# Down products of the experts as three one-pass products of high and low parts, with the low parts of the weights made by GpSimd

## The chip, the cores and the metric

The kernel runs on one core of a Trainium2 chip. The metric is the device time of one execution in microseconds; a kernel's time is the median of its runs.

## The reference, cut to what matters

The program is one inference step of a two-layer decoder trunk over 576 tokens (512 of a prompt, 64 of eight samples) of 1024 values. Each layer mixes tokens and then applies a feed-forward part; in the second layer that part is a mixture of eight SwiGLU experts, two for each token. Only this mixture is touched:

```python
def swiglu(h, w_gu, w_dn):
    g, u = jnp.split(h @ w_gu, 2, axis=-1)
    return (jax.nn.silu(g) * u) @ w_dn

for e in range(N_EXPERTS):          # 8 experts, D_FF_E = 1408, float32
    out = out + comb[..., e:e + 1] * swiglu(h, w_gu[e], w_dn[e])
```

`w_gu[e]` is 1024 x 2816 (the up weights) and `w_dn[e]` 1408 x 1024 (the down weights), all float32.

## The kernel before

The program is written with an explicit instruction stream for each engine and semaphores between them. The tokens are sorted by expert and cut into tasks of up to 128 rows (`CH`) of one expert; with these inputs there are 12 tasks, which a loop on every engine (`Fori(0, T)`) works off. A task takes its expert's weights in six chunks (`NEC`): an up chunk is 1024 x 512 (the last 1024 x 256) and a down chunk 256 x 1024 (the last 128 x 1024).

**SP** issues all weight loads (`load_up`, L455, and the down loads of L484 to L488). There are three slots for up weights (`WR`, 4096 columns each) and two for down weights (the halves of `CA`, "carena"). SP's queue is in order: a load that waits for its slot holds up the loads behind it. It alternates: up chunk c+2, then down chunk c, which may be issued when down product c-2 is done (`e_down`).

**ACT** makes the high part of each up chunk, a copy rounded to the fp32r type, in two halves (`up_split_high`, L789) into one of two buffers ("mixed_high", "h_high"). It then applies silu (L817) and copies the transposed hidden rows from PSUM (`turn_out`, L803).

**DVE** makes the low part, raw minus high, over the raw weights in their slot (`up_split_low`, L1231; its line in the trace is L1237), multiplies silu by the other half of the up product (L1255), splits the next task's rows (`x_split_low`, L1240) and copies the task's result from PSUM (L1259).

**PE** runs, in program order (L1633 to L1643), `up(c)`, `turn_hidden(c-1)`, `down(c-2)`; at a task's end the transposition of the last hidden chunk, `turn_rows` for the next task, and `down(4)`, `down(5)`. An up product is three one-pass products (high x high, high x low, low x high), 24 matmuls for a chunk. A down product uses the raw float32 operands (`ehT` and `CA`), two 512-column matmuls for each 128 rows of weights; the trace shows each of them as two.

**POOL** (GpSimd) only moves rows in the loop: it loads the next task's tokens (`xg`, L548) and stores the result (L551). After the loop it gathers the results and adds the last bias rows (L571).

Of the kernel before, what the change touches and what calls it, by code (L numbers as in the profile page):

```python
# [110 lines left out]
def program(nc, a):  # L111
# [3 lines left out]
    with ctx:  # L115
# [6 lines left out]
        def in_place_of_next(name, width):  # L122
            with nc.sbuf_tensor(name, [P, width], F32R) as t:
                return t

        H = sb("h", KD * TOK)
        MHI = in_place_of_next("mixed_high", KD * TOK)
# [11 lines left out]
        KVZ = sb("kvz", 4 * TOK)  # L139
        GHI = in_place_of_next("hidden_high", 4 * TOK)  # L140
# [4 lines left out]
        PA = sb("parena", 5632)  # L145
        BIAS = sb("bias", NH * SEQ)
        PAR_ = sb("par", DEPTH * NPAR + 2 * KD)
# [68 lines left out]
        up_low = WHI, WMID, WLO  # L216
        ehT = PA[:, 3 * D:3 * D + 512].rearrange("p (s k n) -> p s k n", s=2, k=2)
        esil = PA[:, 3584:4096].rearrange("p (s n) -> p s n", s=2)
# [6 lines left out]
        xf = H[:, 0:2048].rearrange("p (s n) -> p s n", s=2)  # L225
        lnrow = H[:, 2048:4096].rearrange("p (s n) -> p s n", s=2)
        rstd = lambda t, r: SM[0:r, 2 * (t % 2):2 * (t % 2) + 1]
# [40 lines left out]
        w_loaded = [ctx.enter_context(nc.semaphore(f"w_loaded{i}")) for i in range(3)]  # L268
        d_loaded = [ctx.enter_context(nc.semaphore(f"d_loaded{i}")) for i in range(2)]
        kc_spread = ev("kc_spread")  # L270
# [96 lines left out]
        def _(sp):  # L367
# [97 lines left out]


            load_up(None, 0, None)
            load_up(None, 1, None)
            sp.wait_ge(z_full, ZI["ht4"] + 1)
            for i in range(2):  # L470
                sp.dma_start(lnrow[:, i, :], a["ln_rows"][i:i + 1, :].broadcast_to([P, D])).then_inc(lnrow_in, 16)
            sp.wait_ge(task_ready, 1)
            T = sp.value_load(TASK[0:1, 2 * NT:2 * NT + 1], min_val=1, max_val=NT)
            sp.wait_ge(x_loaded, 16)
            with sp.Fori(0, T) as t:
                e = sp.value_load(TASK[0:1, bass.ds(t, 1)], min_val=0, max_val=NE - 1)
                e_next = sp.value_load(TASK[0:1, bass.ds(t + 1, 1)], min_val=0, max_val=NE - 1)
                for c in range(NEC):
                    if c + 2 < NEC:
                        load_up(e, c + 2, t)  # L480
                    else:
                        load_up(e_next, c + 2 - NEC, t + 1)
                    k = c
                    sp.wait_ge(e_down, t * NEC + (c + 1))  # L484
                    src = a["moe_dn"][bass.ds(e, 1), c] if c < NEC - 1 else a["moe_dn_last"][bass.ds(e, 1)]
                    kk = 2 if c < NEC - 1 else 1
                    sp.dma_start(CA[:, (k % 2) * 2048:(k % 2) * 2048 + kk * D],
                                 src.rearrange("a p n -> (a p) n")).then_inc(d_loaded[k % 2], 16)  # L488
            for t in range(5):
# [10 lines left out]
        def _(pool):  # L500
# [64 lines left out]
            for t in range(5):  # L565
                r = P if t < 4 else NS
                if t < 3:
                    pool.wait_ge(var_ready, t + 1)
                    gather(t + 2)
                pool.wait_ge(gained, t + 1)  # L570
                done(nc.gpsimd.tensor_tensor(xf[0:r, t % 2, :], xf[0:r, t % 2, :], lnrow[0:r, 1, :], ALU.add), fin_ready)  # L571

        @block.scalar
        def _(act):
# [225 lines left out]
            with act.Fori(0, T) as t:  # L800
                loop = in_order(act, act_loop)

                def turn_out(c):  # L803
                    k = 2 if c < NEC - 1 else 1
                    act.wait_ge(eT_full, t * NEC + (c + 1))
                    act.wait_ge(e_down, t * NEC + (c + 1))
                    loop(nc.scalar.activation(ehT[:, c % 2, 0:k, :],
                                                     PS[:, 4 + c % 2, 0:k * P].rearrange("p (k n) -> p k n", k=k), ACT.Copy), eT_ready, t * NEC)

                for c in range(NEC):  # L810
                    w = 256 if c < NEC - 1 else P
                    act.wait_ge(e_full, t * NEC + (c + 3))
                    up_split_high(t if c + 1 < NEC else t + 1, (c + 1) % NEC)
                    act.wait_ge(e_full, t * NEC + (c + 4))
                    if c >= 2:
                        act.wait_ge(e_hid, t * NEC + (c - 1))
                    loop(nc.scalar.activation(esil[:, c % 2, 0:w], PS[:, 2 + c % 2, 0:w], ACT.Silu), e_silu, t * NEC)  # L817
                    if c > 0:
                        turn_out(c - 1)
                turn_out(NEC - 1)  # L820
                act.wait_ge(x_turned, t + 2)
# [12 lines left out]
        def _(dve):  # L834
# [412 lines left out]
            with dve.Fori(0, T) as t:  # L1247
                loop = in_order(dve, dve_loop)
                for c in range(NEC):
                    n = 256 if c < NEC - 1 else P  # L1250
                    up_split_low(t if c + 1 < NEC else t + 1, (c + 1) % NEC)
                    dve.wait_ge(e_silu, t * NEC + (c + 1))
                    if c >= 2:
                        dve.wait_ge(eT_full, t * NEC + (c - 1))
                    loop(V.tensor_tensor(ehid[:, c % 2, 0:n], esil[:, c % 2, 0:n], PS[:, 2 + c % 2, n:2 * n], ALU.mult), e_hid, t * NEC)  # L1255
                x_split_low(t + 1)
                dve.wait_ge(e_down, t * NEC + (NEC + 2))
# [34 lines left out]
        def _(pe):  # L1292
# [307 lines left out]
            with pe.Fori(0, T) as t:  # L1600
# [20 lines left out]
                def down(c):  # L1621
                    k_ = c
                    pe.wait_ge(d_loaded[k_ % 2], t * (16 * NEC // 2) + 16 * (k_ // 2 + 1))
# [3 lines left out]
                    for k in range(2 if c < NEC - 1 else 1):  # L1627
                        for n in range(2):
                            at = (k_ % 2) * 2048 + k * D + n * 512
                            last = M(PS[:, 6 + n, :], ehT[:, c % 2, k, :], CA[:, at:at + 512], start=(c == 0 and k == 0), stop=(c == NEC - 1))  # L1630
                    last.then_inc(e_down, 1)
# [69 lines left out]
def layout(v):  # L1701
# [25 lines left out]
    out["moe_gu_last"] = np.stack([rows(gate_up(w, NEC - 1, P)).reshape(P, -1) for w in mg])  # L1727
    out["moe_dn"] = np.stack([np.stack([rows(w[256 * c:256 * (c + 1)]).reshape(P, -1) for c in range(NEC - 1)]) for w in md])
    out["moe_dn_last"] = np.stack([rows(w[256 * (NEC - 1):]).reshape(P, -1) for w in md])
    out["w_router"] = rows(v["moe_w_router"][0])  # L1730
# [60 lines left out]
```

## Time and profile before

| | |
|---|---|
| time, median of 3 runs | 2127.87 us (2126.4 to 2128.36) |
| profiled execution | 2130.53 us, span 2129.0 us |
| PE busy | 1901.0 us, 89% of the span |
| DVE, ACT, POOL busy | 1121.8, 778.5, 69.0 us |
| mean granted TensorE clock | 0.945 |
| expert loop, about | 1425 to 2067 us of the span |

PE's busy share says which engine works most, not that it works at its peak, and it is an average over stages with different limits. The expert loop is the last long stage; its twelve tasks repeat one pattern, so what a change in it is worth is read from one task and multiplied.

### The profile page before, as it was taken

To read this page: it belongs to the slowest core of one execution; us is meant where nothing else is said; L and a number is where in the kernel's file an instruction comes from. 1 tells how busy PE (TensorE), PEld (TensorE's weight loads), DVE (VectorE), ACT (ScalarE), POOL (GpSimd) and SP (SyncE) were. 2 spreads that over 40 slices of the span, in tenths; PEclk is the share of its full clock that TensorE was granted. 3 is DMA by queue.
4 is the path that set the end of the run, shared out by engine and by line. 5 is a ranking of instruction groups with operands and counts; after the bars stand their busy time and mean duration, and the time that the engine had idled before them with its cause. 6 is when DMAs were issued, how large, how long until landed. Compare 5 with 4: busy or idle time off the path is not lost.

```text
span 2129.0 us, 25885 instructions
## 1 busy us (share of the span) xinstructions
PE 1901.0 (89%) x9617; PEld 1475.5 (69%) x9617; DVE 1121.8 (53%) x1984; ACT 778.5 (37%) x1110; POOL 69.0 (3%) x80
## 2 busy tenths in 40 slices
PE   6999789979999999989988899749999999999970
PEld 4777555769999999967765558536666666666650
DVE  2684567444544544437746663335555555555546
ACT  3012455332121121130135452345555555555531
POOL 0000000000000000000000000020000000000003
PEclk9999799999999999999999899859999999999995
DMA  6331001011222222053210000158888888888863
GB/s 237 119 96 60 21 20 40 30 50 60 80 80 80 92 85 82 21 168 117 69 60 20 31 30 26 79 202 327 347 345 346 348 346 346 345 347 342 348 276 125
DMA packets 69404, 332.29 MB, mean 156 GB/s; under 512 B 15682, under 2 KB 28802, under 8 KB 50562
## 3 DMA queue, kind: packets, MB, share of 16 engines
q1 hardware_dynamic: 60498, 303.11, 37.9%
q0 software_dynamic: 7088, 24.43, 3.2%
q10 hardware_dynamic: 1728, 3.54, 0.4%
q8 instruction: 58, 0.95, 0.2%
q14 instruction: 32, 0.26, 0.0%
HBM read 312.26 MB, written 22.85 MB: 157 GB/s over the span
## 4 chain that ended last, share of the span: by engine, by line
PE 77%; DVE 9%; DMA 6%; issue 3%; ACT 3%; POOL 1%; SPq 0%; DVEq 0%; ACTq 0%; POOLq 0%
PE ps L1524 24%; PE ps L1317 15%; PE ps L1612 13%; PE ps L1630 7%; DMA w<-in_moe_gu 5%; PE ps L1477 3%; PE ps L1430 3%; PE ps L1459 2%; PE ps L1329 2%; PE ps L1361 2%; DVE w_middle L1237 1%; PE ps L1475 1%; ACT mixed_high L795 1%; DVE parena L852 1%; PE ps L1442 1%
## 5 line engine op out<-in xcount | busy, mean ns | idle before, releaser
L1317 PE MATMUL ps<-h,w 128*128 128x288 f32 x1024 | 253.1, 410 | 15.7 <-ACT h L604 15.7
L1317 PEld LDWEIGHTS ps<-h,w 128*128 128x128 f32 x1024 | 196.4, 192 | 71.6 <-issue 17.1
L1630 PE MATMUL ps<-carena,parena 128*128 128x512 f32 x528 | 237.2, 593 | 0.2 <-DMA carena<-in_moe_dn_last 0.2
L1612 PE MATMUL ps<-mixed_high,hidden_low 128*128 128x512 f32 x576 | 199.4, 417 | 6.3 <-DVE hidden_low L1242 6.3
L685 ACT ACTIVATE w_high<-w 128x1024 fp32r<-128x1024 f32 x82 | 87.0, 1061 | 265.0 <-PE ps L1524 263.8
L795 ACT ACTIVATE mixed_high<-w 128x2048 fp32r<-128x2048 f32 x74 | 137.6, 1907 | 91.1 <-DMA w<-in_moe_gu 88.9
L1612 PE MATMUL ps<-h_high,hidden_low 128*128 128x512 f32 (+1 forms) x576 | 170.6, 374 | 0.0
L1524 PE MATMUL ps<-h_high,w_high 128*128 128x288 f32 x704 | 151.8, 297 | 14.4 <-DVE h_low L1118 14.4
L1630 PEld LDWEIGHTS ps<-carena,parena 128*128 128x128 f32 x528 | 95.2, 190 | 98.7 <-issue 94.1
L1524 PE MATMUL ps<-h_low,w_high 128*128 128x288 f32 x704 | 151.2, 296 | 0.0
L1524 PE MATMUL ps<-h_high,w_low 128*128 128x288 f32 x704 | 151.0, 296 | 0.0
L1612 PEld LDWEIGHTS ps<-mixed_high,hidden_low 128*128 128x128 f32 x576 | 109.6, 190 | 37.3 <-issue 12.2
L1524 PE MATMUL ps<-hidden_low,w_high 128*128 128x288 f32 x608 | 129.9, 294 | 0.0
L696 ACT ACTIVATE parena<-ps 128x512 f32<-128x512 f32 (+4 forms) x136 | 69.8, 513 | 162.7 <-PE ps L1459 76.1
L890 DVE SCALAR_TENSOR_TENSOR x<-uext,par,x 128x512 f32<-128x512 f32 x240 | 124.4, 518 | 8.6
L795 ACT ACTIVATE h_high<-w 128x2048 fp32r<-128x2048 f32 (+1 forms) x72 | 113.3, 1620 | 38.6 <-DMA w<-in_moe_gu 25.7
L1524 PEld LDWEIGHTS ps<-h_high,w_high 128*128 128x128 f32 x704 | 113.8, 190 | 15.7 <-issue 14.2
L1612 PEld LDWEIGHTS ps<-h_high,hidden_low 128*128 128x128 f32 x576 | 102.6, 188 | 22.8 <-issue 5.7
L1127 DVE TENSOR_TENSOR parena<-parena,ps 128x576 f32<-128x576 f32 x22 | 16.6, 754 | 189.6 <-PE ps L1524 189.6
L1524 PEld LDWEIGHTS ps<-h_low,w_high 128*128 128x128 f32 x704 | 114.0, 190 | 0.0
L1524 PEld LDWEIGHTS ps<-h_high,w_low 128*128 128x128 f32 x704 | 113.8, 189 | 0.0
L1022 DVE TENSOR_TENSOR w_low<-w,w_high 128x1024 fp32r<-128x1024 f32 x82 | 100.5, 1225 | 10.3 <-ACT w_high L685 8.1
(305 smaller groups left out, 3189.7 us busy)
## 6 DMA issues: line engine op xcount, KB each, us to landing
w<-in_moe_gu SPq DMA_DIRECT2D x62, 2048.0 KB, 9.1
carena<-in_moe_dn SPq DMA_DIRECT2D x60, 1024.0 KB, 4.9
w<-in_split_w SPq DMA_DIRECT2D x82, 512.0 KB, 3.6
w<-in_w_in SPq DMA_DIRECT2D x8, 2048.0 KB, 10.5
w<-in_moe_gu_last SPq DMA_DIRECT2D x12, 1024.0 KB, 6.7
parena<-sorted_rows POOLq DMA_DIRECT2D x13, 512.0 KB, 8.6
carena<-in_moe_dn_last SPq DMA_DIRECT2D x12, 512.0 KB, 4.8
expert_rows<-parena POOLq DMA_DIRECT2D x12, 512.0 KB, 4.2
```

The costliest lines, as they stand in the source:

```text
L685: done(nc.scalar.activation(piece_parts[p % 4][0], piece_raw[p % 4], ACT.Copy), w_high)
L696: ins = nc.scalar.activation(dst, src, ACT.Copy)
L795: nc.scalar.activation(up_high[c % 2][:, half], WR[k_ % 3][:, half], ACT.Copy).then_inc(up_high_ready, 1)
L890: ins = V.scalar_tensor_tensor(out=out_, in0=src(k), scalar=par("cw", l, c * CW + k), in1=out_, op0=ALU.mult, op1=ALU.add)
L1022: done(V.tensor_tensor(lo, piece_raw[p % 4], hi.bitcast(F32), ALU.subtract), w_low)
L1317: last = M(PS[0:rows, b + n, 0:HALF], w, act_[:, cols], start=(i == 0), stop=(i == len(steps) - 1))
L1329: last = M(PS[:, b + n, 0:HALF], mean[:, :], sq_[:, k % 2, cols], start=(k == 0), stop=(k == K - 1))
L1430: M(ps[:, 0:(i + 1) * P], qz[:, g, j, cols], kvz[:, 2 - 2 * w, 0:(i + 1) * P], start=True, stop=True).then_inc(s_full, 1)
L1477: last = M(ps, vg[:, part, w * P:(w + 1) * P], p_, start=False, stop=(w == 1 and part == i))
L1524: last = M(PS[:, b + n, 0:HALF], w, act_[:, cols], start=(i == j == 0), stop=(i == len(steps) - 1 and j == 2))
L1612: last = M(PS[:, 2 + c % 2, 0:n], x_[:, k, :], w[:, k, :], start=(k == j == 0), stop=(k == KD - 1 and j == 2))
L1630: last = M(PS[:, 6 + n, :], ehT[:, c % 2, k, :], CA[:, at:at + 512], start=(c == 0 and k == 0), stop=(c == NEC - 1))
```

## The change

Down products become three one-pass products like the up products. For each 128 rows of a down chunk PE multiplies high hidden by high weights, high hidden by low weights and low hidden by high weights, 12 matmuls of 512 columns for a full chunk instead of the 4 float32 matmuls. What makes the parts:

- ACT copies each down chunk to a high part (`down_split_high`), into one of two buffers in the place of `H`.
- GpSimd subtracts it from the raw chunk, in place (128 x 2048, the last 128 x 1024).
- ACT's `turn_out` now writes the high part of the hidden rows, and DVE subtracts it from PSUM for the low part (`hidden_low`).

Raw down weights get four slots, the halves of `CA` and `BIAS`. SP issues the loads in another order, with three up chunks and three down chunks ahead of a task instead of two up chunks. The last layer norm's rows move from `H` to `UE` and `VG`. The last down chunk is padded in DRAM, and only its first 1024 columns are loaded.

```diff
+        DN_FREE = [3 - NEC, 4 - NEC, 2 - NEC, 0, 1, 5 - NEC]
+        DOWN = [(0, 0), (1, 0), (2, 0), (0, 1), (1, 1), (3, 0)]
+        dn_raw = [t[:, 2048 * i:2048 * (i + 1)] for t in (CA, BIAS) for i in range(2)]
+        dn_low = [t[:, 2048 * i:2048 * (i + 1)] for t in (GHI, DLB) for i in range(2)]
+        dn_high = [DHI[:, 2048 * i:2048 * (i + 1)] for i in range(2)]
...
+            def load_down(e, c, t):
+                slot, nth = DOWN[c]
...
+                if t is not None:
+                    sp.wait_ge(e_down, t * NEC + (DN_FREE[c] + 1 + 2))
+                sp.dma_start(dn_raw[slot][:, 0:dn_wide(c)], src.rearrange("a p n -> (a p) n")[:, 0:dn_wide(c)]).then_inc(d_loaded[slot], 16)
...
+            load_up(None, 2, None)
+            load_down(None, 0, None)
+            load_down(None, 1, None)
             sp.wait_ge(z_full, ZI["ht4"] + 1)
+            sp.wait_ge(xd_zero, 32)
+            load_down(None, 2, None)
...
-                for c in range(NEC):
-                    if c + 2 < NEC:
-                        load_up(e, c + 2, t)
-                    else:
-                        load_up(e_next, c + 2 - NEC, t + 1)
...
+                load_up(e, 3, t)
+                load_up(e, 4, t)
+                load_down(e, 5, t)
+                load_up(e, 5, t)
+                load_down(e, 3, t)
+                load_up(e_next, 0, t + 1)
+                load_down(e, 4, t)
+                load_up(e_next, 1, t + 1)
+                load_up(e_next, 2, t + 1)
+                load_down(e_next, 0, t + 1)
+                load_down(e_next, 2, t + 1)
+                load_down(e_next, 1, t + 1)
...
+                for c in range(NEC):
+                    raw, low, high = (w[:, 0:dn_wide(c)] for w in (dn_raw[DOWN[c][0]], dn_low[DOWN[c][0]], dn_high[c % 2]))
+                    pool.wait_ge(dn_high_ready, t * NEC + (c + 1))
+                    nc.gpsimd.tensor_tensor(low, raw, high.bitcast(F32), ALU.subtract).then_inc(dn_low_ready, 1)
...
+                def down_split_high(c):
+                    slot, nth = DOWN[c]
+                    per_task = 32 if slot < 2 else 16
+                    act.wait_ge(d_loaded[slot], t * per_task + 16 * (nth + 1))
+                    act.wait_ge(e_down, t * NEC + (c + 1))
+                    nc.scalar.activation(dn_high[c % 2][:, 0:dn_wide(c)], dn_raw[slot][:, 0:dn_wide(c)], ACT.Copy).then_inc(dn_high_ready, 1)
...
                     up_split_high(t if c + 1 < NEC else t + 1, (c + 1) % NEC)
+                    if c > 0:
+                        down_split_high(c - 1)
...
+                def hidden_low(c):
+                    k = 2 if c < NEC - 1 else 1
+                    hi, lo = (part[:, c % 2, 0:k, :] for part in eh_parts)
+                    dve.wait_ge(eT_high_ready, t * NEC + (c + 1))
+                    loop(V.tensor_tensor(lo, PS[:, 4 + c % 2, 0:k * P].rearrange("p (k n) -> p k n", k=k), hi.bitcast(F32), ALU.subtract), eT_ready, t * NEC)
...
+                    pe.wait_ge(dn_low_ready, t * NEC + (c + 1))
...
+                        for j, (h_, w) in enumerate(((h_hi, w_hi), (h_hi, w_lo), (h_lo, w_hi))):
+                            for n in range(2):
+                                at = k * D + n * 512
+                                last = M(PS[:, 6 + n, :], h_, w[:, at:at + 512], start=(c == k == j == 0),
+                                         stop=(c == NEC - 1 and k == last_k and j == 2))
```

On ACT, these rows stand in the loop's body before the change for chunks 1 and 2 (w0 to w2 are the slots of up weights, "parena" takes silu and the turned hidden rows):

```order
L795 ACTIVATE mixed_high<-w0 128x2048 x2
L814 REGISTER_ALU
L817 ACTIVATE parena<-ps 128x256
L106 REGISTER_ALU
L807 ACTIVATE parena<-ps 128x256
L795 ACTIVATE h_high<-w1 128x2048 x2
L814 REGISTER_ALU
L817 ACTIVATE parena<-ps 128x256
L807 ACTIVATE parena<-ps 128x256
```

And on ACT at the same place after the change (`down_high` is the new buffer):

```order
L824 ACTIVATE mixed_high<-w0 128x2048 x2
L842 REGISTER_ALU
L844 ACTIVATE down_high<-carena 128x2048
L852 REGISTER_ALU
L855 ACTIVATE parena<-ps 128x256
L106 REGISTER_ALU
L836 ACTIVATE hidden_low<-ps 128x256
L824 ACTIVATE h_high<-w1 128x2048 x2
L844 ACTIVATE down_high<-carena 128x2048
L852 REGISTER_ALU
L855 ACTIVATE parena<-ps 128x256
L836 ACTIVATE hidden_low<-ps 128x256
```

A copy of a down chunk now stands between the copies of the up chunk and the silu, and the turned rows go to another buffer (in "hidden_low").

On POOL, this is the loop's body before the change, from the load of the next task's tokens to the store of the result:

```order
L548 DMA parena<-sorted_rows 128x1024
L549 REGISTER_ALU
L550 ISA
L550 TENSOR_LOAD task
L550 ISA x2
L551 ISA
L551 DMA expert_rows<-parena 128x1024
```

And on POOL the same place after the change, down to its third subtraction ("hidden_high" is the low part in the place of "carena", `down_low` that in the place of "bias"):

```order
L573 DMA parena<-sorted_rows 128x1024
L576 ISA
L577 ISA
L577 TENSOR_TENSOR hidden_high<-carena,down_high 128x2048
L576 REGISTER_ALU
L577 TENSOR_TENSOR hidden_high<-carena,down_high 128x2048
L576 REGISTER_ALU
L577 TENSOR_TENSOR down_low<-bias,down_high 128x2048
```

Six subtractions, five of 128 x 2048 and one of 128 x 1024, now stand between the load of the tokens and the store of the result.

## Rows read from the trace of the kernel before

**Rows 1.** Busy time by engine, 100 us within the loop; clock, DMA share, GB/s last

```profile
1600.00:1700.00 100.00, 98.35 (x389) 66.34 (x388) 54.01 (x38) 52.30 (x52) 1.60 (x3) 1.00 0.87 349
```

**Rows 2.** The page's DMA issues: stores of a task's result

```profile
expert_rows<-parena POOLq DMA_DIRECT2D x12, 512.0 KB, 4.2
```

**Rows 3.** Chain that ended last, one task: start us, us, what

```profile
1635.00 0.33 PE ps L1618
1635.33 0.87 PE ps L1595 x8
1636.21 5.15 PE ps L1630 x12
1641.36 11.23 PE ps L1612 x48
1652.59 0.22 PE ps L1618 x2
...
1658.65 3.44 PE ps L1630 x8
...
1687.96 0.33 PE ps L1618
```

**Rows 4.** Groups by line and shape, 1430 to 2060 us: busy us, mean ns, idle before

```profile
L795 ACT ACTIVATE mixed_high<-w 128x2048 fp32r<-128x2048 f32 x72 | 133.9, 1907 | 90.3 <-DMA w<-in_moe_gu 88.9
...
L1237 DVE TENSOR_TENSOR w_middle<-w,mixed_high 128x2048 fp32r<-128x2048 f32 x24 | 53.9, 2289 | 65.7 <-ACT mixed_high L795 65.7
...
L1237 DVE TENSOR_TENSOR w_high<-w,h_high 128x1024 fp32r<-128x1024 f32 x24 | 28.3, 1222 | 3.0 <-ACT h_high L795 1.8
...
L1255 DVE TENSOR_TENSOR parena<-parena,ps 128x256 f32<-128x256 f32 x60 | 25.0, 416 | 54.4 <-ACT parena L817 54.4
L795 ACT ACTIVATE h_high<-w 128x1024 fp32r<-128x1024 f32 x24 | 24.1, 1050 | 12.8 <-DMA w<-in_moe_gu_last 12.8
L807 ACT ACTIVATE parena<-ps 128x256 f32<-128x256 f32 x60 | 23.1, 385 | 1.9
```

**Rows 5.** Timeline of the end, DVE and POOL: start us, us, operation

```profile
2079.20 2.60 DVE L1277 SCALAR_TENSOR_TENSOR qarena<-x,kvz,qarena 128x1024 f32<-128x1024 f32 x2 [12.10 <-DMA x<-expert_rows,slot]
...
2091.07 4.79 DVE L1277 SCALAR_TENSOR_TENSOR qarena<-x,kvz,qarena 128x1024 f32<-128x1024 f32 x2
2091.13 2.34 POOL L571 TENSOR_TENSOR h<-h 128x1024 f32<-128x1024 f32 x1 [4.49 <-DVE h L1268]
...
2116.09 1.22 DVE L1268 TENSOR_TENSOR h<-h 128x1024 f32<-128x1024 f32 x1
...
2117.46 2.34 POOL L571 TENSOR_TENSOR h<-h 128x1024 f32<-128x1024 f32 x1 [6.44 <-DVE h L1268]
2117.48 3.39 DVE L1268 TENSOR_TENSOR h<-h 64x1024 f32<-64x1024 f32 x1 [0.17 <-ACT h L831]
```

**Rows 6.** Timeline of DVE around a POOL memset at 879.83 us

```profile
879.97 0.75 DVE L1127 TENSOR_TENSOR parena<-parena,ps 128x576 f32<-128x576 f32 x1 [8.24 <-PE ps L1524]
880.76 3.76 DVE L1129 CAST hidden_high<-parena 128x576 fp32r<-128x576 f32 x1
```

**Rows 7.** Timeline of DVE, the first low part after a task's end

```profile
1643.15 4.49 DVE L1237 TENSOR_TENSOR w_low<-w,h_high 128x2048 fp32r<-128x2048 f32 x2 [0.53 <-ACT h_high L795]
```

**Rows 8.** Busy time, clock, DMA share and GB/s of two short stretches of the loop

```profile
1440.00:1445.00 5.00, 5.00 (x24) 3.99 (x23) 1.87 (x3) 2.97 (x3) 0.00 (x0) 1.00 1.01 426
1670.00:1672.00 2.00, 2.00 (x8) 1.15 (x7) 1.88 (x3) 1.75 (x2) 0.00 (x0) 1.00 0.00 0
```

**Rows 9.** Busy time and granted clock, 1 us each, around a gap of PE

```profile
298.00:299.00 1.00, 0.00 (x0) 0.00 (x0) 0.93 (x3) 0.00 (x0) 0.00 (x0) 1.00 0.00 0
299.00:300.00 1.00, 0.80 (x6) 0.71 (x7) 0.66 (x4) 0.02 (x1) 0.00 (x0) 1.00 0.00 0
...
301.00:302.00 1.00, 1.00 (x7) 0.99 (x6) 0.32 (x1) 0.67 (x3) 0.00 (x0) 0.50 0.00 0
```

More of the change, by code:

```diff
@@ L216, in program @@
         up_low = WHI, WMID, WLO
-        ehT = PA[:, 3 * D:3 * D + 512].rearrange("p (s k n) -> p s k n", s=2, k=2)
+        DN_FREE = [3 - NEC, 4 - NEC, 2 - NEC, 0, 1, 5 - NEC]
[3 more added lines that the diff above has]
+        dn_high = [DHI[:, 2048 * i:2048 * (i + 1)] for i in range(2)]
+        dn_wide = lambda c: 2 * D if c < NEC - 1 else D
+        eh_parts = [t.rearrange("p (s k n) -> p s k n", s=2, k=2) for t in (GLO[:, 3 * D:3 * D + 512], MHI[:, 4096:4608])]
         esil = PA[:, 3584:4096].rearrange("p (s n) -> p s n", s=2)
@@ L268, in program @@
         w_loaded = [ctx.enter_context(nc.semaphore(f"w_loaded{i}")) for i in range(3)]
-        d_loaded = [ctx.enter_context(nc.semaphore(f"d_loaded{i}")) for i in range(2)]
+        d_loaded = [ctx.enter_context(nc.semaphore(f"d_loaded{i}")) for i in range(4)]
+        dn_high_ready, dn_low_ready, eT_high_ready = (ctx.enter_context(nc.semaphore(n)) for n in ("dn_high_ready", "dn_low_ready", "eT_high_ready"))
         kc_spread = ev("kc_spread")
@@ L806, in turn_out @@
                     act.wait_ge(e_down, t * NEC + (c + 1))
-                    loop(nc.scalar.activation(ehT[:, c % 2, 0:k, :],
-                                                     PS[:, 4 + c % 2, 0:k * P].rearrange("p (k n) -> p k n", k=k), ACT.Copy), eT_ready, t * NEC)
+                    loop(nc.scalar.activation(eh_parts[0][:, c % 2, 0:k, :],
+                                                     PS[:, 4 + c % 2, 0:k * P].rearrange("p (k n) -> p k n", k=k), ACT.Copy), eT_high_ready, t * NEC)
+                def down_split_high(c):
[4 more added lines that the diff above has]
+                    nc.scalar.activation(dn_high[c % 2][:, 0:dn_wide(c)], dn_raw[slot][:, 0:dn_wide(c)], ACT.Copy).then_inc(dn_high_ready, 1)
                 for c in range(NEC):
@@ L1255, in _ @@
                     loop(V.tensor_tensor(ehid[:, c % 2, 0:n], esil[:, c % 2, 0:n], PS[:, 2 + c % 2, n:2 * n], ALU.mult), e_hid, t * NEC)
+                    if c > 0:
+                        hidden_low(c - 1)
+                hidden_low(NEC - 1)
                 x_split_low(t + 1)
@@ L1626, in down @@
                         pe.wait_ge(e_yout, t + 1)
[L1627 to L1630, printed above, removed]
+                    last_k = 1 if c < NEC - 1 else 0
+                    for k in range(last_k + 1):
+                        h_hi, h_lo = (part[:, c % 2, k, :] for part in eh_parts)
+                        for j, (h_, w) in enumerate(((h_hi, w_hi), (h_hi, w_lo), (h_lo, w_hi))):
[3 more added lines that the diff above has]
+                                         stop=(c == NEC - 1 and k == last_k and j == 2))
                     last.then_inc(e_down, 1)
@@ L1727, in layout @@
     out["moe_gu_last"] = np.stack([rows(gate_up(w, NEC - 1, P)).reshape(P, -1) for w in mg])
-    out["moe_dn"] = np.stack([np.stack([rows(w[256 * c:256 * (c + 1)]).reshape(P, -1) for c in range(NEC - 1)]) for w in md])
-    out["moe_dn_last"] = np.stack([rows(w[256 * (NEC - 1):]).reshape(P, -1) for w in md])
+    tail = np.zeros((256 * NEC - DFE, D), np.float32)
+    out["moe_dn"] = np.stack([np.stack([rows(w[256 * c:256 * (c + 1)]).reshape(P, -1) for c in range(NEC)])
+                              for w in (np.concatenate([w, tail]) for w in md)])
     out["w_router"] = rows(v["moe_w_router"][0])
```

25 lines of the change are left out of this document (12 added, 13 removed).

## The prediction

> **What bounds the kernel now.** I read the busy time in stretches first. In the expert loop PE is busy 98% of the time at full clock, DVE 54%, ACT 52%, POOL 2%, and the transfers run at 349 GB/s [rows 1]. Twelve results are stored, so there are twelve tasks [rows 2]. The chain that ended last, followed through one task, runs over PE from the transposition of the last hidden chunk to the same one a task later: 1635.00 to 1687.96, a period of 52.96 us [rows 3]. Its pieces give PE's own work: two up chunks take 11.23 us, one 5.62; a full down chunk 3.44; a chunk and a half 5.15; a transposition of a hidden chunk 0.22; the turned rows 0.87. With half an up chunk for the last (2.8): 5 x 5.62 + 2.8 + 5.5 x 3.44 + 5 x 0.22 + 0.33 + 0.87 = 52.1 us. PE waits 0.9 us in a task, so PE is the bound, and its down products are 18.9 us of it.
>
> **What the change removes.** 24 up matmuls of 512 columns take 5.62 us, so one takes 0.234 us. A full down chunk becomes 12 of these, 2.81 us instead of 3.44, and 5.5 chunks save 5.5 x 0.63 = 3.5 us. PE's work falls to 48.6 us in a task, 41.6 us less over twelve. That is all the change can save while PE is the bound.
>
> **What it adds.** ACT: five copies of 2048 columns at 1.91 us and one of 1024 at 1.05 [rows 4], 10.6 us in a task. At 52.3% of 52.96 us it has 27.7 us of work, and with this 38.3, below 48.6: hidden behind PE, though in order ahead of silu. DVE: five `hidden_low` at 0.42 us, the price of the product of the same 128 x 256 shape [rows 4], and a shorter one, 2.4 us, to 31 us. The float32 copy of the hidden rows (0.385 us [rows 4]) stays, only its target changes. POOL: the trace has no 2048-column subtraction on POOL. The nearest row is its 1024-column addition with two inputs in SBUF, 2.34 us [rows 5]. Twice that is 4.68; twice the time by which it holds DVE up (2.19, below) is 4.38. I take 4.5 between them, and 2.2 for the short chunk: 5 x 4.5 + 2.2 = 24.7 us in a task. Taken alone, each engine stays below PE.
>
> The GPSIMD page of the Trainium skill (GPSIMD Engine Reference, "3.1 Elementwise — side-by-side cycle accounting") has 4497 ns for a 2048-element float32 addition; by it the sum would be the same.
>
> **They can't be taken alone.** At the end of the program POOL's additions overlap DVE's operations. Two `SCALAR_TENSOR_TENSOR` of DVE take 2.60 us by themselves and 4.79 when a POOL addition of 2.34 us starts beside them, 2.19 more. DVE's multiplication takes 1.22 us by itself and 3.39 beside such an addition, 2.17 more, though it has fewer partitions to do [rows 5]. POOL's own 2.34 us does not grow. So DVE stood still for nearly the whole of POOL's operation. All these have two tensors from SBUF. A POOL memset holds up a DVE cast in the same way (3.76 us for 576 columns), but not a DVE subtraction that reads PSUM (0.75 us, just ahead of it) [rows 6].
>
> The Trainium skill says the same as a rule (SBUF — State Buffer, "Who interferes with whom"): a VectorE operation with two SBUF inputs and a GpSimd operation that reads SBUF shut each other out, and whichever issues second waits for the whole of the first. These rows agree, 2.17 to 2.19 of 2.34 us. By the rule the change loses; if the two ran side by side, as its cost on each engine alone would have it, it would gain.
>
> DVE's low parts of the up weights (L1237) have two SBUF inputs, raw and high. In a task they take 10 x 2.289 + 2 x 1.222 = 25.3 us [rows 4]. POOL's new subtractions also have two, 24.7 us. Together they are 50.0 us that must stand one behind the other; at the 18 handovers some 0.05 to 0.15 us of start-up may overlap (3.39 is 0.17 less than 1.22 + 2.34), so 49.5 us. The pair alone now asks for more than PE's 48.6.
>
> **Where neither can run.** Both sit behind a loop of waits at a task's end, so the pair idles too. From the start of the last transposition (1635.00 [rows 3]) DVE does not begin the next low part before 1643.15 [rows 7], 8.15 us later: it must copy the result from PSUM behind the last down product, and is in order. With 4.22 instead of 5.15 us for the last one and a half down chunks it is 7.2. Ahead of it lies the product that the transposition waits for, 0.3 us. In these 7.5 us POOL has one short low part left, 2.2 us (its full chunk 4 came between the two halves of the next up chunk's low part and is what the transposition then waits for). The pair idles 5.3 us. Then DVE takes up chunk 1 of the new task, 4.6 us, to 11.8 us behind the transposition. The next low part needs ACT's high half, 1.91 us [rows 4], which overwrites a buffer that up chunk 0 reads; that ends at 0.33 + 0.87 + 4.22 + 5.62 = 11.0, silu is 0.4 more, so 13.3. The pair idles 1.5 us again: POOL's first chunk comes only behind that copy on ACT. Elsewhere one of the two always has a request waiting.
>
> **The sum.** 49.5 + 5.3 + 1.5 = 56.3 us for a task, against 52.96: 3.3 more, 40 us over twelve. At the ends: down chunk 2 now loads while the tokens are scattered, 1 MB at 426 GB/s [rows 8], 2.5 us at most, and some 3 MB more are in flight when the last task ends; I take 1 us each. Against the profiled execution, 2130.5 + 40 + 2 = 2172.5; the median of the runs is 2.7 us (0.12%) below that execution, so **2170 us**.
>
> Bounds for a task: with POOL at 4.38 (24.1 us) and 2 us saved at handovers the pair needs 47.4; without the second idle stretch, 52.7 us, level with now. With POOL at 4.68 it needs 51.1 and 57.9 with the idle time. PE would wait some 8 us in a task, and a gap of about 2 us on PE was followed by the granted clock's fall from 2.4 to 1.2 GHz (1.00 to 0.50) [rows 9]; I take 3.4 us at half clock behind such a gap, an estimate above the 2 us that these rows show: 1.7 us more if it delays the end of up chunk 0, so 59.6.
>
> **The loads.** A task moves 11.5 MB of up and 5.8 MB of down weights and 1.05 MB of rows, 18.4 MB. Stretches of the loop run at 426 GB/s and others stand at 0, because the next load waits for its slot [rows 8]; at 426 a task's bytes need 43 us, below everything above. The new order brings the loads forward, and what it could save is part of PE's 0.9 us of waiting. It costs only issues on SP, off the path.
>
> **Rivals.** (a) *The down products gain what PE saves* (ends on the other side). POOL's operations would have to hold DVE up for less of their time than those at the end of the program do, as when they begin while DVE reads PSUM or waits. DVE has 48.6 - 25.3 = 23 us in a task in which it isn't at the low parts. The period would be PE's 48.6 and about 1.2 us of wait at the end of a task, 49.8: 38 us less, with 2 at the ends **2092 us**. The point that decides is POOL's hold for a full chunk: at 3.9 us the sum is level (24.8 + 5.5 x 3.9 + 6.8 = 53.0), and at 3.1 the pair no longer bounds. For it speaks only that POOL's spans are rough; against it, the lengths of DVE's own.
>
> (b) *POOL always goes first and PE's clock falls*: low parts wait twice, PE's gaps grow, 59.6 us, +80: **2210 us**.
>
> (c) *It comes out level*: handovers cheap and the idle stretches filled, 52.7 to 53.3 us, within 4 us of **2128**.
>
> (d) *The transfers are the bound and the change does nothing*: were 349 GB/s a ceiling, a task's bytes would need 52.6 us, so also **2128**, if the pair did not hold it. Against it stand the 426 GB/s and the idle stretch of rows 8. The Trainium skill gives about 358 GB/s for each core (HBM Reference, "Specifications (TRN2)"), 51.3 us as an estimate, 2108 us without the blocking; the 426 here is above it.
>
> **Numbers.** The forecast has 0.73, (a) 0.13, (b) 0.07, (c) and (d) together 0.07. A measurement here can tell 0.2%, about 4 us. Faster 0.13, within 0.2% 0.07, slower 0.80. The forecast alone lies between 53.4 and 59.3 us for a task, 2134 to 2206 us. Widened to take in (b), the range is 2132 to 2212 us, and what it leaves out is (a), (c) and (d), 0.20.
>
> **What will show it.** Right: the spans of L1276 (DVE's low parts) get a second cluster several us above 2.29, each beside a POOL L577 of about 4.5; period 55 to 58 between result stores; PE idle 6 to 9 us in a task, the largest part ahead of the last L1667, released by DVE; a full down chunk 2.8 us. Wrong: L1276 stays at 2.29 beside a running L577; or L577 is much shorter than 4.4; or PE waits for weights.

## The result and the profile after

The changed kernel takes 2180.96 us (median of 4 runs, 2179.47 to 2186.03), beside 2128.11 us (2126.4 to 2132.81) for the kernel before in the same comparison: a ratio of 1.0234, 95% interval 1.0214 to 1.0255, slower by 2.3%. The forecast was 2170 us, with a range of 2132 to 2212. The profiled execution took 2182.29 us, span 2180.4, against 2130.53 before: 51.8 us more.

The page, engines' busy time and the chain that ended last, by engine and by line:

```profile
PE 1900.9 (87%) x9881; PEld 1549.5 (71%) x9881; DVE 1288.5 (59%) x2056; ACT 896.3 (41%) x1182; POOL 451.0 (21%) x152
...
PE 59%; POOL 15%; issue 10%; DVE 9%; DMA 4%; ACT 2%; POOLq 1%; DVEq 0%; ACTq 0%; SPq 0%
```

PE is as busy in sum as before (1900.9 us against 1901.0), although it has less to do. The loop says why. The first row below answers to [rows 1], the second is exactly ten tasks (columns as there, the granted clock third from the end):

```profile
1600.00:1700.00 100.00, 91.11 (x393) 72.74 (x394) 75.13 (x44) 67.81 (x57) 58.84 (x16) 0.96 0.84 332
1552.00:2120.00 568.00, 515.27 (x2281) 413.24 (x2279) 427.55 (x260) 376.60 (x327) 326.27 (x80) 0.95 0.83 323
```

PE now stands idle for 8.9 of 100 us, where it was 1.65, and its clock is below full. DVE's busy time rose by 21 of 100 us, and only some 4 of that is new work (2.4 us a task). The result stores give the period, here with POOL's subtractions (L577) of one task between two stores (timeline of POOL: start us, us, operation, in brackets idle before and releaser):

```profile
1495.19 0.58 POOL L580 DMA_DIRECT2D expert_rows<-parena  x1 [8.91 <-issue]
...
1608.14 0.58 POOL L580 DMA_DIRECT2D expert_rows<-parena  x1 [4.75 <-issue]
...
1617.29 5.33 POOL L577 TENSOR_TENSOR hidden_high<-carena,down_high 128x2048 fp32r<-128x2048 f32 x1 [2.73 <-ACT down_high L844]
1625.34 6.15 POOL L577 TENSOR_TENSOR hidden_high<-carena,down_high 128x2048 fp32r<-128x2048 f32 x1 [2.71 <-ACT down_high L844]
1631.57 6.53 POOL L577 TENSOR_TENSOR down_low<-bias,down_high 128x2048 fp32r<-128x2048 f32 x1
1638.05 6.62 POOL L577 TENSOR_TENSOR hidden_high<-carena,down_high 128x2048 fp32r<-128x2048 f32 x1
1651.48 5.26 POOL L577 TENSOR_TENSOR hidden_high<-carena,down_high 128x2048 fp32r<-128x2048 f32 x1 [6.81 <-ACT down_high L844]
1656.69 2.41 POOL L577 TENSOR_TENSOR down_low<-bias,down_high 128x1024 fp32r<-128x1024 f32 x1
1665.40 0.58 POOL L580 DMA_DIRECT2D expert_rows<-parena  x1 [6.31 <-issue]
...
1721.17 0.58 POOL L580 DMA_DIRECT2D expert_rows<-parena  x1 [4.75 <-issue]
...
2120.03 0.58 POOL L580 DMA_DIRECT2D expert_rows<-parena  x1 [6.35 <-issue]
```

The mean period is (2120.03 - 1495.19) / 11 = 56.80 us; the kernel before has 53.04 by the same rows of its trace (1484.97 to 2068.44). Tasks come in two lengths, 57.26 us (1608.14 to 1665.40) and 55.77 (1665.40 to 1721.17); the last took 58.39. DVE's side of the same task:

```profile
1613.63 4.49 DVE L1276 TENSOR_TENSOR w_high<-w,mixed_high 128x2048 fp32r<-128x2048 f32 x2 [1.49 <-ACT mixed_high L824]
...
1621.68 5.29 DVE L1276 TENSOR_TENSOR w_middle<-w,h_high 128x2048 fp32r<-128x2048 f32 x2 [2.76 <-ACT h_high L824]
...
1627.92 12.32 DVE L1276 TENSOR_TENSOR w_low<-w,mixed_high 128x2048 fp32r<-128x2048 f32 x2 [0.16 <-ACT mixed_high L824]
...
1641.16 5.72 DVE L1276 TENSOR_TENSOR w_high<-w,h_high 128x1024 fp32r<-128x1024 f32 x2
...
1647.83 4.49 DVE L1276 TENSOR_TENSOR w_middle<-w,mixed_high 128x2048 fp32r<-128x2048 f32 x2 [0.16 <-ACT mixed_high L824]
...
1664.59 4.49 DVE L1276 TENSOR_TENSOR w_low<-w,h_high 128x2048 fp32r<-128x2048 f32 x2 [0.53 <-DVE parena L1308]
```

Two halves of a low part take 4.49 us when POOL is quiet or begins behind them, as in [rows 7], and 12.32 when three of POOL's subtractions stand around them. Laid beside each other, the two lists have one of the pair at work at a time: where two spans overlap, the later one ends about one operation's length behind the end of the earlier. Over the loop, one group of low parts is long and another keeps its length (groups by line, 1480 to 2125 us):

```profile
L1276 DVE TENSOR_TENSOR w_low<-w,mixed_high 128x2048 fp32r<-128x2048 f32 x22 | 131.2, 6004 | 6.1 <-ACT mixed_high L824 5.9
...
L1276 DVE TENSOR_TENSOR w_low<-w,h_high 128x2048 fp32r<-128x2048 f32 x22 | 49.4, 2289 | 5.9 <-DVE parena L1308 5.9
```

PE's waits in those ten tasks (line waited at, releaser: us in total, times, longest) and the granted clock around two of them:

```profile
PE ps L1661 <- DVE w_low L1276: 28.9, 10, 2.9
PE ps L1682 <- POOL hidden_high L577: 21.0, 11, 2.2
```

```profile
1641.00:1642.00 1.00, 1.00 (x4) 0.75 (x3) 0.88 (x2) 0.00 (x0) 1.00 (x1) 0.50 0.10 41
...
1643.00:1644.00 1.00, 1.00 (x3) 0.78 (x3) 1.00 (x1) 0.00 (x0) 1.00 (x1) 0.50 0.00 0
...
1658.00:1659.00 1.00, 1.00 (x4) 0.81 (x3) 0.00 (x0) 0.99 (x2) 1.00 (x1) 0.50 1.00 426
...
1661.00:1662.00 1.00, 1.00 (x6) 0.82 (x5) 0.00 (x0) 0.98 (x2) 0.00 (x0) 0.95 0.93 393
```

PE waits twice in a task: 2.9 us in the middle of up chunk 4 for DVE's low part, and 2.0 us ahead of down chunk 4 for POOL's. In these ten tasks the granted clock falls from 2.4 to 1.2 GHz sixteen times, for 3.4 us each (read in stretches of 1 us): behind every one of the ten gaps in up chunk 4, and behind six of the ten ahead of down chunk 4.

### The profile page after: what moved, and what is told of

It reads as the page before. It is cut to its first block, busy times and chain, and to the rows that moved or that the text cites. A ratio compares the mean times of both kernels' runs of the same rounds, so it can differ in the third digit from the quotient of the medians.

```text
span 2180.4 us, 26884 instructions
## 1 busy us (share of the span) xinstructions
PE 1900.9 (87%) x9881; PEld 1549.5 (71%) x9881; DVE 1288.5 (59%) x2056; ACT 896.3 (41%) x1182; POOL 451.0 (21%) x152
## 4 chain that ended last, share of the span: by engine, by line
PE 59%; POOL 15%; issue 10%; DVE 9%; DMA 4%; ACT 2%; POOLq 1%; DVEq 0%; ACTq 0%; SPq 0%
PE ps L1573 23%; PE ps L1366 15%; POOL hidden_high L577 12%; PE ps L1526 3%; PE ps L1682 3%; PE ps L1479 3%; POOL down_low L577 2%; DMA expert_rows<-parena 2%; PE ps L1508 2%; PE ps L1378 2%; PE ps L1410 2%; PE ps L1524 1%; PE ps L1661 1%; DVE x L1041 1%; DVE parena L891 1%
## 5 line engine op out<-in xcount | busy, mean ns | idle before, releaser
L577 POOL TENSOR_TENSOR hidden_high<-carena,down_high 128x2048 fp32r<-128x2048 f32 x48 | 276.2, 5755 | 164.0 <-ACT down_high L844 164.0
L1661 PE MATMUL ps<-mixed_high,hidden_low 128*128 128x512 f32 x576 | 205.6, 427 | 41.1 <-DVE w_low L1276 34.8
L1661 PEld LDWEIGHTS ps<-mixed_high,hidden_low 128*128 128x128 f32 x576 | 117.3, 204 | 74.7 <-DVE w_low L1276 40.0
L1661 PE MATMUL ps<-h_high,hidden_low 128*128 128x512 f32 (+1 forms) x576 | 161.2, 358 | 0.2 <-DVE w_middle L1276 0.2
L548 POOL MEMSET qarena<- 128x5120 f32 x1 | 4.4, 4380 | 741.0 <-PE ps L1573 741.0
L1276 DVE TENSOR_TENSOR w_low<-w,mixed_high 128x2048 fp32r<-128x2048 f32 x24 | 143.4, 6015 | 6.4 <-ACT mixed_high L824 6.2
```

What stands on the lines that cost most here:

```text
L577: nc.gpsimd.tensor_tensor(low, raw, high.bitcast(F32), ALU.subtract).then_inc(dn_low_ready, 1)
L1276: V.tensor_tensor(up_low[k_ % 3][:, half], WR[k_ % 3][:, half], up_high[c % 2][:, half].bitcast(F32), ALU.subtract).then_inc(up_low_ready, 1)
L1661: last = M(PS[:, 2 + c % 2, 0:n], x_[:, k, :], w[:, k, :], start=(k == j == 0), stop=(k == KD - 1 and j == 2))
```

## The experiments

**Theory.** POOL's subtractions and DVE's low parts exclude each other, so that the pair's time and its idle stretches set the period. **Rivals.** What costs is something else that came with the change: POOL's time by itself (its result is late), the loads and slots, or the added work on ACT and PE. Line numbers in an experiment's rows are a few off those of the changed kernel; the operands say which operation it is. All diffs are against the changed kernel.

| run | us | the kernel before: its median, or the ratio to it with 95% interval | period, us |
|---|---|---|---|
| e1 no low parts of down weights | 2080.18 (one run) | 2129.95 | 48.5 |
| e2 POOL writes only | 2098.43 (one run) | 2129.95 | 50.45 |
| e3 POOL subtracts twice | 2439.77 (one run) | 2129.95 | 78.65 |
| e4 low parts on DVE | 2096.95 | 0.9854 [0.9822, 0.9886] | 50.3 |
| e5 loads and slots only | 2120.53 | 0.9938 [0.9916, 0.9960] | 51.92 |
| e6 POOL does half the columns | 2082.3 (one run) | 2133.92 | 48.66 |
| e7 POOL in two halves | 2166.07 (one run) | 2133.92 | 55.56 |
| e8 low parts on DVE, placed; late load | 2095.6 | 0.9818 [0.9797, 0.9839] | 49.59 |
| e9 shared by POOL and DVE; late load | 2193.16 | 1.0274 [1.0258, 1.0290] | 58.08 |

Periods are from the first and last result store, as above. Two executions of one kernel differ by up to 13 us in these comparisons (2124.3 to 2136.9 for the kernel before), so a single run tells differences well above that.

**e1: POOL subtracts nothing.** Four lines of POOL's loop go, and PE waits for the high part and reads it twice.

```diff
-                for c in range(NEC):
...
-                    nc.gpsimd.tensor_tensor(low, raw, high.bitcast(F32), ALU.subtract).then_inc(dn_low_ready, 1)
...
-                    w_hi, w_lo = dn_high[c % 2], dn_low[DOWN[c][0]]
-                    pe.wait_ge(dn_low_ready, t * NEC + (c + 1))
+                    w_hi, w_lo = dn_high[c % 2], dn_high[c % 2]
+                    pe.wait_ge(dn_high_ready, t * NEC + (c + 1))
```

> POOL makes no low part; the second of the three products uses the high weights again, so the low part of the down weights is left out and PE, ACT, DVE and the loads have the same work as in the changed kernel. Theory (POOL's and DVE's subtractions shut each other out): DVE's low parts of the up weights are back at 2.29 us, a task takes PE's 48.6 us and 1 to 2 us of waiting, 49.6 to 50.6, the whole 2092 to 2106 us. Rival 1 (ACT's six added copies ahead of silu, or the new order of the loads, hold PE up): a task stays above 54 us, the whole above 2145 us.

2080.18 us, below the range that the theory gave. In the loop the chain that ended last runs over PE alone, without a wait in the task shown, and the groups of DVE's low parts are back at one length:

```profile
1594.28 5.62 PE ps L1657 x24
1599.90 0.22 PE ps L1663 x2
1600.12 2.81 PE ps L1678 x12
```

```profile
L1272 DVE TENSOR_TENSOR w_low<-w,mixed_high 128x2048 fp32r<-128x2048 f32 x22 | 49.4, 2289 | 18.9 <-ACT mixed_high L820 18.9
```

The added work of ACT, DVE (`hidden_low`) and PE's new products costs nothing beyond PE's own 48.5 us: the rest of the change works. POOL's subtraction alone turns 48.5 into 56.8, 8.3 us a task.

**e2: POOL is as long at work, but only writes.** Three memsets over the raw chunk take the subtraction's place, chained so that they run one after the other; the low products read the high part.

```diff
-                    nc.gpsimd.tensor_tensor(low, raw, high.bitcast(F32), ALU.subtract).then_inc(dn_low_ready, 1)
+                    for i, n in enumerate((dn_wide(c), dn_wide(c), dn_wide(c) // 2)):
+                        if i:
+                            pool.wait_ge(dn_set, t * (2 * NEC) + (2 * c + i))
+                        pool.sem_inc(dn_once, 1)
+                        nc.gpsimd.memset(raw[:, 0:n], 0.0).then_inc(dn_set if i < 2 else dn_low_ready, 1)
```

> POOL only writes: for each down chunk three memsets of 2048, 2048 and 1024 columns over the raw weights, about 4.4 us by the 4.38 us of the 5120-column memset before, and PE waits for the last; the low part of the down weights is left out (the high part is used in its place). Theory (it is the reading of SBUF by both that shuts out): DVE's low parts stay at 2.29 us, a task takes 49.6 to 51.5 us, the whole 2092 to 2116 us. Rival 2 (POOL's part is simply 4.5 us late, whatever it does): a task stays at 55 to 57 us, the whole 2160 to 2185 us.

2098.43 us. POOL is busy 227.61 of 438 us of the loop, some 26 us a task, as much as the subtractions' own time, and DVE doesn't notice (groups by line):

```profile
L581 POOL MEMSET carena<- 128x2048 f32 x80 | 145.1, 1813 | 109.0 <-ACT down_high L848 102.6 <-POOL carena L581 6.1
...
L1280 DVE TENSOR_TENSOR w_low<-w,mixed_high 128x2048 fp32r<-128x2048 f32 x20 | 44.9, 2288 | 10.5 <-ACT mixed_high L828 10.5
```

PE waits for the last memset ahead of down chunk 4 (17.5 us, 11 times, at most 1.7). So a late result of POOL's own length is worth some 2 us a task (50.45 against 48.5); the other 6.3 come with the subtractions, from what they and DVE's do to each other.

**e3: POOL's cost doubled.** A second subtraction over the low part, behind the first; the low products use what is left.

```diff
+                    pool.wait_ge(dn_once, t * NEC + (c + 1))
+                    nc.gpsimd.tensor_tensor(low, low.bitcast(F32), high.bitcast(F32), ALU.subtract).then_inc(dn_low_ready, 1)
```

> POOL subtracts the high part twice, one operation behind the other, so the low part is wrong and POOL's reading is doubled. Theory: the pair needs 25.3 + 2 x 24.7 = 74.7 us in a task, with 2 to 7 us of common idle time 76 to 81 us, the whole 2410 to 2470 us. Rival 2 (POOL is late, but does not hold DVE up): POOL's own 49.4 us and a few us of waits set the period, 52 to 60 us, the whole 2120 to 2225 us.

2439.77 us, 78.65 us a task: 21.85 more for 24.7 more of POOL's own time. The time follows what is added to the pair almost one for one, and more of DVE's subtractions are long: this group, at 2.29 us in the ten tasks of the changed kernel, has a mean of 6.1:

```profile
L1278 DVE TENSOR_TENSOR w_middle<-w,mixed_high 128x2048 fp32r<-128x2048 f32 x14 | 85.1, 6120 | 1.0 <-DVE mixed_high L1295 0.2
```

It speaks against the rival of a late POOL, which had 52 to 60 us, but less sharply than e2: POOL's own length was doubled too, and PE does wait for POOL here.

**e4: the same subtraction, on DVE.** It stands in DVE's order behind the next up chunk's low part.

```diff
+                def down_low(c):
...
+                    dve.wait_ge(dn_high_ready, t * NEC + (c + 1))
+                    V.tensor_tensor(low, raw, high.bitcast(F32), ALU.subtract).then_inc(dn_low_ready, 1)
...
                     up_split_low(t if c + 1 < NEC else t + 1, (c + 1) % NEC)
+                    if c > 0:
+                        down_low(c - 1)
...
+                down_low(NEC - 1)
                 hidden_low(NEC - 1)
```

> DVE makes the low parts of the down weights too, ahead of its product with silu, and POOL none; the result is complete. Theory: each costs 2.29 us on DVE, 12.7 us in a task, DVE has about 44 us of work in a task, below PE's 48.6, nothing is shut out, a task takes 49.6 to 51 us, the whole 2092 to 2110 us, faster than before. Rival 3 (an engine that makes two kinds of low parts in order is late with one of them, whoever it is): 53 us or more, the whole 2130 to 2170 us.

2096.95 us: faster than the kernel before by 1.5%. All of the subtraction is on the already busier engine, and the period falls by 6.5 us. DVE does a full chunk in half of POOL's time, and PE waits, but for 0.3 us, only ahead of one transposition:

```profile
L1288 DVE TENSOR_TENSOR hidden_high<-carena,down_high 128x2048 fp32r<-128x2048 f32 x41 | 93.6, 2284 | 0.0
```

```profile
PE ps L1671 <- DVE parena L1304: 13.4, 10, 1.9
```

**e5: the loads, slots and order alone.** Down products use the raw float32 operands again; no down part is split.

```diff
-                    w_hi, w_lo = dn_high[c % 2], dn_low[DOWN[c][0]]
-                    pe.wait_ge(dn_low_ready, t * NEC + (c + 1))
+                    slot, nth = DOWN[c]
+                    pe.wait_ge(d_loaded[slot], t * (32 if slot < 2 else 16) + 16 * (nth + 1))
...
+                            last = M(PS[:, 6 + n, :], ehT[:, c % 2, k, :], dn_raw[slot][:, at:at + 512],
```

> Only the four slots and the new order of the loads, with the float32 down products of before, no added copies and no work on POOL; the result is complete. Theory (the loads are not what costs): PE needs its 52.1 us of before in a task and may lose the 0.9 us of waiting; some 4 us are lost ahead of the loop, where the load of down chunk 2 runs beside the scattering of the tokens: 2118 to 2132 us. Rival 1 (the order of the loads holds PE up): 2140 us or more.

2120.53 us, 0.6% faster than before; in this stretch of the loop PE has not one wait:

```profile
1552.00:1990.00 438.00, 438.00 (x1741) 300.21 (x1740) 246.74 (x169) 239.17 (x229) 8.52 (x16) 1.00 0.90 353
```

So the loads are no cause of the loss; they give back the 0.9 to 1.1 us that PE waited for in a task.

**e6 and e7: the length of POOL's turn and the pair's sum.** In e6 POOL subtracts the first half of each chunk's columns, and PE reads that half twice; in e7 POOL does all of it as two instructions of half the length.

```diff
+                    n = dn_wide(c) // 2
+                    nc.gpsimd.tensor_tensor(low[:, 0:n], raw[:, 0:n], high[:, 0:n].bitcast(F32), ALU.subtract).then_inc(dn_low_ready, 1)
```

```diff
+                    n = dn_wide(c) // 2
+                    nc.gpsimd.tensor_tensor(low[:, 0:n], raw[:, 0:n], high[:, 0:n].bitcast(F32), ALU.subtract)
+                    nc.gpsimd.tensor_tensor(low[:, n:2 * n], raw[:, n:2 * n], high[:, n:2 * n].bitcast(F32), ALU.subtract).then_inc(dn_low_ready, 1)
```

> POOL subtracts only half of the columns of each down chunk, and PE takes these columns for both halves, so half of the low part is left out. Theory: POOL's reading falls to 12.4 us in a task, the pair needs 25.3 + 12.4 + about 7 of idle time, 44.5 us, below PE's 48.6; a task takes 49 to 51.5 us, the whole 2085 to 2112 us. Rival 5 (each turn of POOL costs a fixed wait, six a task, whatever its length): a task stays above 54 us, the whole above 2145 us.

> POOL makes the same low part in two operations of half the width, so that DVE can come in between; the result is complete. Theory (the sum of both engines' reading bounds): the sum stays at about 50 us and PE's waits move, a task takes 54.5 to 58 us, the whole 2150 to 2195 us. Rival 6 (it is the length of one blocking operation that counts, 4.5 us against 2.2): PE's waits halve, 52 to 53.5 us, the whole 2118 to 2140 us.

e6 took 2082.3 us, as fast as without any: 25.3 + 12.4 us of the pair fit under PE's 48.5 with room, and PE waits 0.1 us a task (its loop below). e7 took 2166.07: the same sum in shorter turns gives back 1.2 of the 8.3 us. By these two runs the sum is the bulk of the cost and the length of a turn little; e9 shows that the sum alone doesn't decide. The loop of e6, and PE's waits in e7:

```profile
1552.00:1990.00 438.00, 437.18 (x2061) 357.06 (x2061) 297.05 (x234) 341.89 (x298) 159.33 (x72) 1.00 0.97 377
```

```profile
PE ps L1684 <- POOL hidden_high L579: 35.4, 17, 2.7
PE ps L1669 <- DVE parena L1303: 8.1, 3, 2.7
```

**e8: e4 with two places moved.** At chunk 5 the down low part goes behind the silu product, which e4's wait was for, and down slot 2 loads behind the first rows instead of beside the scatter.

```diff
-            load_down(None, 2, None)
             sp.wait_ge(out_state, 16 * 16)
...
             sp.wait_ge(x_loaded, 16)
+            load_down(None, 2, None)
...
+                    if 0 < c < NEC - 1:
+                        down_low(c - 1)
                     dve.wait_ge(e_silu, t * NEC + (c + 1))
...
+                    if c == NEC - 1:
+                        down_low(c - 1)
```

> As the kernel in which DVE makes the down weights' low parts, with two moves: at the last chunk DVE does its product with silu ahead of the low part of down chunk 4, and SP loads the first task's down chunk 2 only once the first tokens have been loaded; the result is complete. Theory: PE's wait of about 1.5 us ahead of the last transposition goes (48.6 to 49.3 us in a task), and the scattering of the tokens is 4 us shorter again: 2079 to 2092 us. Rival: the low part of down chunk 4 is then late for its own product and the wait only moves, 2093 to 2099 us.

2095.6 us, 1.8% below the kernel before (one of the six executions took 3754 us; it is in this median, which is 2094.88 without it, and not in the ratio). That it is faster than e4 isn't shown: the two intervals overlap. It took the rival's side: the wait moved more than it went, now ahead of down chunk 4 for its `hidden_low`, 0.9 us a task instead of 1.4.

```profile
PE ps L1688 <- DVE mixed_high L1294: 9.2, 10, 1.5
```

The late load did what it should: from the scatter's first issue to the first rows' load it is 19.8 us, 22.7 in the changed kernel and 20.2 before.

**e9: POOL and DVE share each full chunk,** 1024 columns each; DVE's part has its place as in e8, and the load is late.

```diff
-                    nc.gpsimd.tensor_tensor(low, raw, high.bitcast(F32), ALU.subtract).then_inc(dn_low_ready, 1)
+                    n = dn_wide(c) // 2 if c < NEC - 1 else D
+                    nc.gpsimd.tensor_tensor(low[:, 0:n], raw[:, 0:n], high[:, 0:n].bitcast(F32), ALU.subtract).then_inc(dn_low_ready, 1)
...
+                    raw, low, high = (w[:, D:2 * D] for w in (dn_raw[DOWN[c][0]], dn_low[DOWN[c][0]], dn_high[c % 2]))
+                    dve.wait_ge(dn_high_ready, t * NEC + (c + 1))
+                    V.tensor_tensor(low, raw, high.bitcast(F32), ALU.subtract).then_inc(dn_low_dve, 1)
...
+                        if k == 1:
+                            pe.wait_ge(dn_low_dve, t * (NEC - 1) + (c + 1))
```

> The low part of each full chunk is shared: GpSimd subtracts its first 1024 columns (and the whole short chunk), VectorE the other 1024, and TensorE waits for each before it reads it; the load of down slot 2 is issued late, behind x_loaded. Theory (GpSimd's subtractions exclude VectorE's two-input subtractions, whichever begins first; what costs is the length of a turn): a task holds GpSimd's five halves, about 12.4 us, and VectorE's two-input work 25.3 + 4 halves of 1.15 + 2.4, some 44 us together, under TensorE's 48.6, and a GpSimd turn is 2.2 to 2.4 us long instead of 4.5, which the up chunk's slack covers: 48.6 to 49.6 us a task, 2076 to 2092 us. Rival (any GpSimd turn puts TensorE's waits back, whatever its length): 50.5 us a task or more, 2100 us or more, slower than the run with all low parts on VectorE.

2193.16 us: slower than the changed kernel, and 58.08 us a task instead of the 48.6 to 49.6 that the theory was taken to give; the rival's side came true. Groups of the whole run, then DVE's timeline of one task:

```profile
L578 POOL TENSOR_TENSOR hidden_high<-carena,down_high 128x1024 fp32r<-128x1024 f32 x48 | 153.5, 3197 | 233.8 <-ACT down_high L845 233.8
...
L1293 DVE TENSOR_TENSOR hidden_high<-carena,down_high 128x1024 fp32r<-128x1024 f32 x48 | 133.7, 2785 | 0.4
```

```profile
1618.14 3.43 DVE L1293 TENSOR_TENSOR hidden_high<-carena,down_high 128x1024 fp32r<-128x1024 f32 x1
...
1644.47 1.22 DVE L1293 TENSOR_TENSOR hidden_high<-carena,down_high 128x1024 fp32r<-128x1024 f32 x1
```

The exclusion is plain: DVE's half takes 1.22 us when POOL is quiet and 3.43 when POOL's half, freed by the same copy of ACT, has begun first. What fell is my working. I compared the pair's sum (44 us) with PE's 48.6 as if DVE's standing were idle time of the pair. It isn't: DVE works in order, silu products and PSUM copies stand behind its low parts, and so each of POOL's turns lengthens DVE's own chain. A half takes POOL 2.3 us (3.2 to 3.4 with its waits) and saves DVE 1.1. DVE was busy 494.2 of 568 us (row below, behind PE and PEld), 50.5 us a task, and it also idled some 7 us a task behind PE and ACT; that is the period.

```profile
1552.00:2120.00 568.00, 506.37 (x2253) 402.91 (x2251) 494.20 (x305) 375.65 (x326) 205.73 (x79) 0.95 0.81 317
```

This account is worked out behind the result and no run tests it. e9 doesn't separate the length of a turn from its place, since POOL's part has a wait of DVE's own behind it; e7 bears on the length alone.

## Why the prediction was right, step by step

**The pair excludes itself: right, and it is the cause.** The spans of L1276 get a second cluster, 4.9 to 6.7 us for the group above, beside L577; the low one is still at 2.29 us. e1, e2 and e4 together show the cause: without POOL's subtractions, with POOL as long at work but only writing, and with the same subtractions all on DVE, the loss is gone. The Trainium skill's rule (SBUF — State Buffer, "Who interferes with whom") says one thing that the prediction did not use: that GpSimd writing alone does not hold up a VectorE operation with two SBUF inputs. e2 agrees, their mean stayed at 2288 ns. That whoever comes second waits holds for POOL too: its spans of 5.26 to 6.62 us in the task shown contain its wait for DVE.

**POOL's 4.5 us: right.** POOL's chunk at 1651.48 ends at 1656.74, and DVE's pair ahead of it ends at 1652.32: 4.42 us of its own. Where the sign was given as "L577 of about 4.5", the span itself is longer by that wait, which the prediction didn't say.

**49.5 + 5.3 + 1.5 = 56.3 us: near in sum, in part by luck; measured 56.80.** In the task of 57.26 us the pair idles from 1659.10 (POOL's short chunk ends) to 1664.59, 5.49 us; from 1669.1 to 1670.9 of the next task's start, 1.8; and from 1646.88 to 1647.83, 0.95, a stretch that the sum didn't have, in which DVE does a product and `hidden_low` and POOL still waits for ACT. That leaves 49.0 us for the pair, 1.0 below its 50.0. The prediction's own 0.05 to 0.15 us at 18 handovers come to 0.9 to 2.7, but its sum took off 0.5. In the shorter task the last down chunks run at full clock, the first of these stretches is 3.9 us (1716.42 to 1720.35), and the pair again has 49.1. So the 5.3 meets the 5.49 only with the 1.57 us in it that the slow clock costs (below), and errors both ways nearly cancel: the sum took the pair 0.5 us too long and the first stretch, at full clock, 1.4; it left out the slow clock, the 0.95 and 0.3 of the second stretch. That the terms add up proves little by itself, as any period is the pair's work and its idle time: in e9 the pair's work is some 44 us, by my estimate, and the task takes 58.08.

**Where PE waits: wrong.** The step that failed is that POOL's full chunk 4 comes between the two halves of the next up chunk's low part, and that the last transposition waits for it. It waited there only in the first task (4.8 us, below). In the others ACT's copy of chunk 4 is late (POOL idle 6.81 us for it at 1651.48), DVE has both halves done by then, and PE waits for POOL ahead of down chunk 4 instead, 2.0 us. The larger wait is one that the sum didn't place at all: POOL's chunks 1, 2 and 3 come one right behind the other, each takes a turn between two halves of DVE, and the low part of up chunk 4 is 2.9 us late. PE's idle time is 52.7 us in ten tasks, 5.3 a task and not 6 to 9.

```profile
PE ps L1667 <- DVE parena L1301: 4.8, 1, 4.8
```

**The clock: a term that stood only in the upper bound.** The loop's mean granted clock is 0.95, so 0.05 x 56.8 = 2.8 us a task. The prediction had 1.7 for one gap, as a bound, from 3.4 us at half clock; the length is what the sixteen falls here show (the gap of [rows 9] was followed by a longer one: the trace before still has 0.50 at 306 to 307 us), but there are two gaps in a task. The chain shows one such price, the last one and a half down chunks at the lower and at the full clock:

```profile
1656.79 6.02 PE ps L1682 x18
...
1714.11 4.45 PE ps L1682 x18
```

1.57 us more, and this is about the difference between the two lengths of a task, 57.26 and 55.77. Both gaps ahead of these lasted 2.04 us; why the clock fell after one and not after the other is open. From PE's side the period then adds up as well: 48.5 of work (e1) + 5.3 + 2.8 = 56.6.

**The ends: mis-sized.** I took 1 us for down slot 2 loading beside the scatter and 1 us for the tail. The scatter's stretch grew from 20.2 to 22.7 us, the 2.5 that stood as the bound; the tail didn't change. The first task, which the prediction had as long as the others, is 5.9 us longer than before, 2.1 beyond the others' 3.8. Against the sum's 2172.5 the profiled execution has 9.8 us more: 7.3 from the tasks (11 x 3.76 + 5.9 = 47.3 instead of 40), 0.5 from the ends, and 2.0 from ahead of the scatter, which began between 1388.4 and 1396.2 us in the runs with the change and at 1393.4 before, so that this part isn't told from the spread.

**The rivals.** (a) needed POOL to hold DVE up for less than 3.9 us a chunk, and it holds it up to 4.4 (the longest 128x2048 span of L1276 is 6.70 us, against 2.29). Its 2092 us is about what the same subtractions give where nothing shuts them out (e4: 2097, e8: 2096). (b) has its second wait and its fallen clock in the trace, but smaller than it put them: 56.8 us and not 59.6. (c) and (d) fall with the result, and e5, whose loads go in the same order, runs PE without a wait.

## What to carry to other kernels

Before work goes to GpSimd beside VectorE, add up for both the operations that read two tensors from SBUF, and treat that sum as the time of one engine, which the period can't go below; where VectorE also feeds the bound engine in order, each of GpSimd's turns counts as VectorE's own. By that account GpSimd must be quicker at the work than VectorE to relieve it, and here it took twice as long (4.5 against 2.29 us for 128 x 2048): the "free" engine cost 2.3%, and the same subtractions on the busier one won 1.5 to 1.8%. Look too for a gap that the new wait opens on TensorE; its price is not its length alone.

## What was not expected of the hardware

- A POOL memset of 128 x 2048 float32 takes 1.81 us, and 26 us a task of them left DVE's two-input subtractions at 2288 ns (e2), though the memset of [rows 6] stood beside a DVE cast that took 3.76 us (0.46 at the median of that line).
- Two gaps of PE of the same 2.04 us were followed once by 3.4 us at 1.2 GHz and once by full clock, so that equal tasks took 57.26 or 55.77 us.
- The exclusion works in both directions at the grain of one instruction: POOL's subtraction spanned up to 6.62 us behind a DVE operation, and DVE's pair 12.32 us between three of POOL's.
